# State-space rotations and input table: made by VectorE between the query, key and value tiles, none by GpSimd

### What does this kernel compute?

```python
def s5_mixer(xn, w_in, lam_re, lam_im, b_re, b_im, c_re, c_im, d_skip, log_dt, w_glu):
    u = (xn @ w_in).astype(f32)
    lam = lax.complex(lam_re, lam_im)
    dt = jnp.exp(log_dt)[:, None]
    a_bar = jnp.exp(lam * dt)                              # powers and rotations of it
    b_bar = ((a_bar - 1.0) / lam)[..., None] * b_mat       # the input table
    ...
    # chunked scan: s_t = a_bar * s_(t-1) + b_bar u_t ; y = Re(c_mat s) + d_skip * u
    g = jax.nn.gelu(y)
    val, gate = jnp.split(g @ w_glu, 2, axis=-1)
    return val * jax.nn.sigmoid(gate)

# the first layer, where the tables are made in passing
w = na_wqkv[j]
ql, kl, vl = jnp.split((u_lat @ w).reshape(B, L, 3, H, dh), 3, axis=2)   # and qc, kc, vc of u_ctx
ql, qc = rms_norm(ql, na_q_gain[j]), rms_norm(qc, na_q_gain[j])
kl, kc = rms_norm(kl, na_k_gain[j]), rms_norm(kc, na_k_gain[j])
```

### Which lines change?

GpSimd's helpers and calls for the input table and the rotations go away, and VectorE calls the same operations in pieces: `rotations(u)` after given tiles of `qk0` and after each unit of `v0`. GpSimd keeps the stores. Those of the powers and the table wait for the fourth count of `pre_v`, and that of the rotations for the fifth, before the fifth load of the attention bias.

```diff
                         if s.name == "v1" and jj == 1:
                             att_max(ATT1, 0, 32)
                             qk_scale(ST["k1"], 0, 1, 2)
-                        if s.name == "v0" and i * body + jj == 7:
-                            att_max(ATT0, 0, 0)
+                        if s.name == "qk0":
+                            for u in ROTATIONS_AT.get(i * 4 + jj, ()):
+                                rotations(u)
+                        if s.name == "v0":
+                            rotations(16 + i * 4 + jj)
+                            if i * body + jj == 7:
+                                att_max(ATT0, 0, 0)
...
+            def bbar_part(im):
+
+                d, t = bbar[:, im], rot0[:, 2, :, 0:SSM_H]
+                link(TT(d, b_in[:, 0], (v(23), v(16))[im].unsqueeze(2).to_broadcast([P, PAIRS, SSM_H]), ALU.mult))
+                link(TT(t, b_in[:, 1], (v(16), v(23))[im].unsqueeze(2).to_broadcast([P, PAIRS, SSM_H]), ALU.mult))
+                link(TT(d, d, t, (ALU.subtract, ALU.add)[im]))
+
+
+            def rot_double(n, re=True, im=True):
+
+                b = [rot0[:, k, :, n - 1].unsqueeze(2).to_broadcast([P, PAIRS, n]) for k in (0, 1)]
+                a, t = [rot0[:, k, :, 0:n] for k in (0, 1)], rot0[:, 2, :, 0:n]
+                dr, di = rot0[:, 0, :, n:2 * n], rot0[:, 1, :, n:2 * n]
+                if re:
+                    link(TT(dr, a[0], b[0], ALU.mult))
+                    link(TT(t, a[1], b[1], ALU.mult))
+                    link(TT(dr, dr, t, ALU.subtract))
+                if im:
+                    link(TT(di, a[0], b[1], ALU.mult))
+                    link(TT(t, a[1], b[0], ALU.mult))
+                    link(TT(di, di, t, ALU.add))
+
+            ROTATIONS_AT = {0: (1,), 1: (2,), 2: (3,), 3: (0,), 7: (4, 5, 6), 11: (7, 11)}
+
+            def rotations(u):
+
+                if u == 0:
+                    dve.wait_ge(b_in_in, 16)
+                    bbar_part(0)
+                elif u == 11:
+                    bbar_part(1)
+                    dve.nop().then_inc(pre_v, 1)
+                elif u == 1:
+                    cmul(v(20), v(21), v(9), v(8), v(9), v(8), v(22))
+                elif u == 2:
+                    cmul(v(17), v(18), v(20), v(21), v(20), v(21), v(22))
+                elif u == 3:
+                    cmul(rot0[:, 0, :, 0], rot0[:, 1, :, 0], v(17), v(18), v(17), v(18), v(22))
+                elif 4 <= u < 8:
+                    rot_double(2 ** (u - 4))
+                elif u in (16, 17):
+                    rot_double(16, re=(u == 16), im=(u == 17))
+                elif u == 18:
+                    link(dve.tensor_copy(rot0[:, 2, :, :], v(7).unsqueeze(2).to_broadcast([P, PAIRS, NCH])))
+                    link(dve.memset(rot0[:, 2, :, 0:1], 0.0))
+                    dve.nop().then_inc(pre_v, 1)
...
-            TT(v(16), v(18), v(15), ALU.mult).then_inc(rot_small, 1)
+            link(TT(v(16), v(18), v(15), ALU.mult))
             stage("qk0")
             stage("v0")
...
-            pool.wait_ge(rot_small, 1)
-            pool.wait_ge(b_in_in, 16)
-            for im in range(2):
-                bbar_part(im)
-            cmul(v(20), v(21), v(9), v(8), v(9), v(8), v(22))
-            cmul(v(17), v(18), v(20), v(21), v(20), v(21), v(22))
-            cmul(rot0[:, 0, :, 0], rot0[:, 1, :, 0], v(17), v(18), v(17), v(18), v(22))
-            for k in range(5):
-                rot_double(2 ** k)
-            link(pool.tensor_copy(rot0[:, 2, :, :], v(7).unsqueeze(2).to_broadcast([P, PAIRS, NCH])))
-            link(pool.memset(rot0[:, 2, :, 0:1], 0.0))
             pool.wait_ge(pre_e, 4)
-            pool.dma_start(rot_dram, rot0[:, :, :, :]).then_inc(rot_saved, 16)
+            pool.wait_ge(pre_v, 4)
             pool.dma_start(pw_dram, pw[:, 0:2]).then_inc(pre_saved, 16)
             pool.dma_start(bbar_dram, bbar[:, :, :, :]).then_inc(pre_saved, 16)
             pool.wait_ge(S["unit"], CREDIT + 2)
             pool.dma_start(con[:, N_EARLY:], cons[:, N_EARLY:]).then_inc(late_in, 16)
...
+                if b == 4:
+                    pool.wait_ge(pre_v, 5)
+                    pool.dma_start(rot_dram, rot0[:, :, :, :]).then_inc(rot_saved, 16)
                 if b >= 4:
                     pool.wait_ge(att_m, 2 * (b - 4) + 2)
```

More of the change, by code:

```diff
@@ L353, in program @@
         row_made, row_copied = sem("silu_row_made"), sem("silu_row_copied")
-        pair_made, rot_small = sem("x_pairs_summed"), sem("rotation_inputs")
+        pair_made = sem("x_pairs_summed")
         ss0, x_in, pre_cout, pre_zero = sem("ss0"), [sem(f"x_in{n}") for n in range(4)], sem("pre_ca_out"), sem("pre_zero")
@@ L2639, in _ @@
             pool.dma_start(con[:, N_EARLY:], cons[:, N_EARLY:]).then_inc(late_in, 16)
+            chain = Chain(pool, pool_chain)
+            link = chain.link
             for b in range(HEADS):
```

### Where does the old version spend its time?

The page is one execution under the profiler, slowest core; times in us unless marked ns, Lnnn a source line. Parts: engine busy times, 40 slices in busy tenths (PEclk is TensorE's granted clock), DMA queues, the critical chain, the costliest instruction groups (busy, mean ns, idle before and its releaser), DMA issues.

```text
span 1657.3 us, 32430 instructions
## 1 busy us (share of the span) xinstructions
PE 1591.9 (96%) x11886; PEld 1416.6 (85%) x11886; DVE 1273.1 (77%) x2150; ACT 863.5 (52%) x1490; POOL 168.2 (10%) x250
## 2 busy tenths in 40 slices
PE   6999999899999999799899999789999999999999
PEld 5778767688888888685799999789999999799999
DVE  6799786888767877679678787777887687588874
ACT  5664585343223433357564555255555577665552
POOL 0660120000000014140001112000000000000000
PEclk9999999999999999999999999989999999999999
DMA  9357451445667755350356668735555644165564
GB/s 373 117 202 255 150 141 38 128 154 187 199 196 230 266 199 149 119 175 11 113 175 212 213 198 294 284 103 177 178 184 184 203 154 164 39 191 182 185 191 140
DMA packets 81598, 292.25 MB, mean 176 GB/s; under 512 B 10816, under 2 KB 12864, under 8 KB 79568
## 3 DMA queue, kind: packets, MB, share of 16 engines
q1 hardware_dynamic: 69680, 249.09, 45.8%
q0 software_dynamic: 11808, 41.68, 7.6%
HBM read 270.74 MB, written 18.68 MB: 175 GB/s over the span
## 4 chain that ended last, share of the span: by engine, by line
PE 80%; DVE 14%; ACT 2%; issue 2%; DMA 1%; DVEq 0%; ACTq 0%; SPq 0%; POOLq 0%
PE bank L792 23%; PE bank L794 23%; PE bank L793 23%; DVE bank L2401 1%; DVE prob L2419 1%; PE bank L868 1%; DVE w_lo L1804 1%; PE bank L870 1%; PE bank L869 1%; DVE stat L2407 1%; DVE bank L1816 1%; DVE ada_raw L1817 1%; PE bank L1045 1%; PE bank L1013 1%; PE bank L892 1%
## 5 line engine op out<-in xcount | busy, mean ns | idle before, releaser
L792 PE MATMUL bank<-u_hi,w_hi 128*128 128x256 f32 (+1 forms) x1936 | 614.3, 317 | 28.4 <-DVE u_lo L2272 19.0
L793 PE MATMUL bank<-u_lo,w_hi 128*128 128x256 f32 (+1 forms) x1936 | 601.4, 311 | 0.0
L794 PE MATMUL bank<-u_hi,w_lo 128*128 128x256 f32 (+1 forms) x1936 | 601.2, 311 | 0.0
L1804 DVE TENSOR_TENSOR w_lo<-raw,w_hi 128x1024 fp32r<-128x1024 f32 x372 | 455.3, 1229 | 138.6 <-ACT w_hi L1305 126.6
L1305 ACT ACTIVATE w_hi<-raw 128x1024 fp32r<-128x1024 f32 x360 | 376.1, 1051 | 173.8 <-PE bank L794 139.3
L792 PEld LDWEIGHTS bank<-u_hi,w_hi 128*128 128x128 f32 x1936 | 373.0, 193 | 57.2 <-issue 35.0
L793 PEld LDWEIGHTS bank<-u_lo,w_hi 128*128 128x128 f32 x1936 | 373.1, 193 | 22.0 <-issue 3.8
L794 PEld LDWEIGHTS bank<-u_hi,w_lo 128*128 128x128 f32 x1936 | 373.0, 193 | 18.8
L792 PE MATMUL bank<-hid_hi,w_hi 128*128 128x512 f32 (+1 forms) x512 | 174.1, 340 | 0.0
L794 PE MATMUL bank<-hid_hi,w_lo 128*128 128x512 f32 (+1 forms) x512 | 172.1, 336 | 0.0
L793 PE MATMUL bank<-hid_lo,w_hi 128*128 128x512 f32 (+1 forms) x512 | 172.0, 336 | 0.0
(11 more groups left out here) (351 smaller groups left out, 2266.8 us busy)
## 6 DMA issues: line engine op xcount, KB each, us to landing
raw<-weights SPq DMA_DIRECT2D x372, 512.0 KB, 3.6
ada_raw<-ada_w SPq DMA_DIRECT2D x80, 512.0 KB, 4.1
ada_first<-ada_w SPq DMA_DIRECT2D x16, 512.0 KB, 14.3
bias_sb<-bias_na POOLq DMA_DIRECT2D x16, 256.0 KB, 3.3
toep_dram<-zeros POOLq DMA_DIRECT2D x8, 512.0 KB, 8.7
bat_dram<-bat POOLq DMA_DIRECT2D x16, 256.0 KB, 4.4
ca_dram<-ca POOLq DMA_DIRECT2D x16, 256.0 KB, 3.8
s_bat<-bat_dram POOLq DMA_DIRECT2D x4, 1024.0 KB, 8.7
```

The source lines that it names most:

```text
L792: pe.matmul(dst, wh, hi[:, kt, xs], start=first, stop=False)
L793: pe.matmul(dst, wh, lo[:, kt, xs], start=False, stop=False)
L794: return pe.matmul(dst, wl, hi[:, kt, xs], start=False, stop=final)
L1804: TT(w_lo[:, slot, :], raw[:, slot, :], w_hi[:, slot, :].bitcast(F32), ALU.subtract).then_inc(S["lo"], 1)
```

### What were the times without the change?

| | |
|---|---|
| time, median of 3 | 1659.85 us (1659.24 to 1662.54) |
| the profiled execution | 1659.04 us, span 1657.3 us |
| PE busy | 1591.9 us (96%) |
| DVE busy | 1273.1 us (77%) |
| ACT busy | 863.5 us (52%) |
| POOL busy | 168.2 us (10%) |
| granted TensorE clock, mean | 0.989 |
| chain that ended last | PE 80%, DVE 14%, ACT 2% |

### What happened to the run time?

About level: a run takes 0.36% more time than it did.

| | before | after |
|---|---|---|
| time, median (range) of 5 | 1659.85 us (1659.24 to 1663.14) | 1667.55 us (1666.69 to 1668.49) |
| ratio, 95% interval | | 1.0036 (1.0025 to 1.0047), slower |
| the profiled execution | 1659.04 us, span 1657.3 us | 1668.05 us, span 1666.3 us |
| PE busy | 1591.9 us | 1595.0 us |
| DVE busy | 1273.1 us | 1281.4 us |

The interval of the ratio is 4.1 to 7.8 us, with 6.0 us in the middle. The forecast was 2 us, with 1665.5 us as its upper end.

The account below looks back on a forecast made before the run. TensorE has almost no gap in the query and key tiles; VectorE's lag at the first value product decides the cost. Lag of +2.5, +3.1, then +2.0 us: 1659.9 + 2 gives about 1661.5 us, between 1658.0 and 1665.5.

Parts of the forecast that it names:

- a term of 2.0 us for the later start: At the first value product: VectorE's lag after twelve tiles, +2.0 us, makes it start about 2 us later.
- Where it acts: First value product: it waited 0.50 us for VectorE's one late tile; that lag decides what the change costs.
- TensorE's other small wait: The one other TensorE wait VectorE's lag might cause, under 1 us; can shrink but only lengthens the first value product's wait.
- What leaving GpSimd gives back: Query and key tiles: VectorE gets back about 4.1 + 5.7 us, and about 1 us among the first four.
- The added pieces: VectorE operations: 0.23 us from start to start for 32 columns; estimates 0.31, 0.44, 0.65 us for 128, 256, 512.
- the two blocks: VectorE's added work before the end of the second four tiles, 4.7 us, and of the third four, 4.6 us.
- The lag: VectorE against today: +2.5 us after four tiles, +3.1 us after eight, +2.0 us after twelve.
- the terms that the forecast names for the first four tiles: Three complex products, 4.1 us, the first in idle time; half the input table, 1.9 us; about 1 us given back.
- The 1657.5 us on its faster side: Small operations cost less, freed time is more, VectorE ends up ahead, both waits go; faster by over 0.2%: 0.09.
- the two waits that would go: TensorE's 0.50 us at the first value product and its one other possible wait for VectorE, under 1 us.
- everything behind follows: After the first value product starts about 2 us later, all later work shifts with it.
- the slower risk: Stores of the table and rotations move later into the value tiles' weight traffic; slower: 0.23.

### Why was the prediction wrong: right place and sign, a third of the size?

The main cause: the pieces put on VectorE between the query and key tiles make it reach the scaling of the fourteenth tile late, so the first value product waits 4.82 us instead of 0.50 us and starts about 3.1 us later, and TensorE then runs part of the way at half clock, which costs another 2.4 us. With 4.7 us of these pieces moved behind the first value unit, the wait is gone and the time is 1660.04 us, 0.9993 of before, where the change as made gives 1.0036. The forecast, 1661.5 us with 1665.5 us as its upper end, had a term of 2.0 us for the later start and none for the clock. It gave 0.68 to a time within 0.2% of before and 0.23 to a slower one; 1667.55 us came.

- **Where it acts: right.** The forecast named the first value product's wait for VectorE as what passes a lag on to the end. It grew from 0.50 to 4.82 us and shrank one for one (to 2.10 us) when 2.75 us of VectorE's work were moved away. The wait grew by 4.3 us while the product started only 3.1 us later, because TensorE reached that place 1.2 us sooner: the forecast had said that TensorE's other small wait can shrink but only makes this one longer.
- **What leaving GpSimd gives back: nearly right.** The forecast took 4.1 and 5.7 us for VectorE in the second and third group of four tiles. With the tables made by nobody (and their transfers issued 57 us earlier) VectorE was busy 22.39 and 22.42 us there, against 26.19 and 27.79 us before: 3.8 and 5.4 us. That most of such time is not TensorE's was right too: that kernel was at 0.9995 of before (0.9986 to 1.0004), with the first value product 1.9 us sooner in its trace. The Trainium skill, SBUF — State Buffer, section "Who interferes with whom", says that a VectorE instruction with two SBUF inputs contends with a GpSimd instruction that reads SBUF, and that one with at most one SBUF input, outside the two-port modes, does not. The trace agrees: the low-part subtraction, both inputs in SBUF, took 2.06 us beside GpSimd and 1.22 us alone, while the first scaling product, with one input in PSUM, took 0.75 us in both.
- **The added pieces: too small.** The forecast took 4.7 and 4.6 us for the two blocks; they ran 5.1 us each. From start to start an operation of 32 columns took 0.26 us in the doublings and not 0.23 (the first two complex products did take 0.23), one of 128 columns 0.33 and not 0.31, one of 256 columns 0.45 and not 0.44, one of 512 columns 0.72 and not 0.65.
- **The lag: 3.1 us, not 2.0.** Measured within the traces, from the start of the fourth weight slot's low part, which lies ahead of all changed work: VectorE entered the second group of tiles 2.8 us later than before (forecast 2.5), the third 3.8 us later (forecast 3.1), the fourth 3.1 us later (forecast 2.0). Of the 1.1 us too little, 0.3 came among the first four tiles and 0.4 in each of the two groups behind, all in the same direction. The first figure was partly luck: the terms that the forecast names for the first four tiles (4.1 us of complex products with the first, 1.4 us, in idle time, 1.9 us of table, about 1 us given back) make 3.6 us and not 2.5. The missing 1.1 us are not in its text; the trace of the kernel before has two idle times of VectorE there, 0.60 and 0.61 us, that can have taken them up. The 1657.5 us on its faster side do not come out of its numbers either: the two waits that would go are under 1.5 us together, which gives 1658.4 us.
- **The clock: the step that failed.** The forecast stopped at the later start ("everything behind follows"). It made no term for what an idle TensorE does next. After TensorE had waited 4.82 us for a bank the granted clock averaged 0.58 and 0.74 in the stretches of 5 us from 145 and 150 us, and the value stage took 45.14 instead of 42.76 us. With the lag of 3.1 us alone the time would have been about 1663 us, inside the stated range. With 18 useless products in the gap the clock stayed at 1.00, the stage took 42.75 us, and the time fell from 1.0036 to 1.0020 of before, by 2.7 us (uncertain by about 2.5 us), though the first value product started no earlier. The Trainium skill, TensorE: Matmul & The Clock Gate, section "What's actually happening", says that the clock gate follows how busy the array has been and that half rate is the default state. The trace agrees: useless products in the gap were enough to keep the clock at 1.00.
- **The sum.** 3.1 us of lag and 2.4 us of clock are 5.5 us; the ratio gives 6.0 (4.1 to 7.8). The half microsecond between them is within the interval and not explained. Behind the first attention scores the profiled execution of after is another 1.1 us longer (1473.95 against 1472.82 us), but that of the kernel with 4.7 us moved has the same 1473.93 us there and no loss in time, so this is no part of the cause that could be shown.
- **The later transfers: named as the slower risk, not the cause here.** In the kernel before, the same delay of the stores cost about 2.8 us (1664.22 us, 1.0017); in its one profiled execution, the slowest of 12, a modulation unit landed 1.9 us after VectorE wanted it. In the changed kernel VectorE shows no such wait before the value tiles, and with most of those bytes issued early again it took 1667.52 us (1.0033).
- **The slow start of the profiled execution: not the change.** Its 2.4 us (the low part of the fourth weight slot at 55.02 and not 52.65 us) are there before the first moved instruction, and kernels with the old VectorE program show them as well.

### What carries over to other kernels?

Before work is put on an engine that runs without idle time, write down its lag at each hand-over to the engine that sets the pace, block by block, and price small dependent operations by the distance of their starts, not by their durations. If the sum opens a gap of several microseconds in front of TensorE, add what its clock does behind the gap; moving one block past the hand-over (4.7 us moved; 7.1 us gained here, 4.7 of the wait and 2.4 of the clock) can be worth more than its own length. Time that an engine off the path gets back, here 9.2 us, is worth only as much as it closes such gaps: here 2.3 us at most.

### What did the runs show of the hardware?

- The gap cost more than its own time. TensorE's gaps of 4.8 us were followed by half clock for part of 10 us in both kernels that had them (the value stage took 2.4 and 2.2 us longer); after a gap of 2.10 us the clock stayed at 1.00, while after one of 2.46 us in another kernel (the kernel before with late stores) it averaged 0.73 and 0.93 and the stage took 44.26 us, 1.5 us more. Each is one profiled execution, so no boundary between the two follows.
- Stores and a load of 2.2 MB in all, issued at 131 instead of 112 us of the span (and the store of the rotations later still), cost the kernel before about 2.8 us; in the profiled execution a modulation unit of 512 KB landed 1.9 us late. In the changed kernel, with three quarters of the 2.2 MB issued early again, the time was 1.0033 of before and not measurably different from 1.0036.
- Profiled executions with the same TensorE and VectorE programs up to there differ by 2 us and more early on: the low part of the fourth weight slot started at 52.65, 54.64 and 55.38 us. The 35 runs of the kernel before range from 1658.41 to 1665.09 us.
